# Attention's exponentials and mask products over two groups at once, with scores made four groups ahead

### What is the reference?

```python
def one_block(args):
    ...
    q_lat = jnp.einsum("bthd,chd->bthc", qb, w_uk)
    att = jnp.einsum("bthc,btkc->bthk", q_lat, c_sel).astype(jnp.float32) * B_HEAD_DIM ** -0.5
    att = jnp.where(valid[:, :, None, :], att, -jnp.inf)
    p = jax.nn.softmax(att, axis=-1).astype(c_sel.dtype)
    o_lat = jnp.einsum("bthk,btkc->bthc", p, c_sel)
    return jnp.einsum("bthc,chd->bthd", o_lat, w_uv)
```

### What does the change do?

Banks 0 to 3 become two PSUM tensors of 1024 columns. One exponential and one mask product now cover two groups (a pair P = G // 2), in two slots of 1024 columns where there were four of 512. Scores are made four groups ahead. TensorE waits for the exponential and for the product once for two groups. ScalarE does the pair's exponential in the round of its odd group, VectorE the pair's product in the round of its even one; everything else keeps its round.

```diff
-    ps = [st.enter_context(nc.psum_tensor("ps%d" % i, [128, 512], F32)) for i in range(8)]
+    pw = [st.enter_context(nc.psum_tensor("pw%d" % i, [128, 1024], F32)) for i in range(2)]
+    ps = [pw[i // 2][:, i % 2 * 512:(i % 2 + 1) * 512] for i in range(4)]
+    ps += [st.enter_context(nc.psum_tensor("ps%d" % i, [128, 512], F32)) for i in range(4, 8)]
...
-    Es = [V((173 + s) * KB, [512], BF16) for s in range(4)]
-    PTs = [V((177 + s) * KB, [512], BF16) for s in range(4)]
+    Es = [V((173 + 2 * s) * KB, [1024], BF16) for s in range(2)]
+    PTs = [V((177 + 2 * s) * KB, [1024], BF16) for s in range(2)]
...
-    AHEAD = 3
+    AHEAD = 4
...
-            if G >= 4:
-                pe.wait_ge(a_E, G - 3)
+            if G >= 4 and G % 2 == 0:
+                pe.wait_ge(a_E, G // 2 - 1)
...
-            pe.wait_ge(v_PT, G + 1)
+            if G % 2 == 0:
+                pe.wait_ge(v_PT, G // 2 + 1)
             for k in range(4):
-                last = pe.matmul(ps[4 + B % 2][:, 0:129], lhsT=PTs[G % 4][:, k * 128:(k + 1) * 128], rhs=Vaug[h % 2][:, 4 * sg + k, :],
+                last = pe.matmul(ps[4 + B % 2][:, 0:129], lhsT=PTs[G // 2 % 2][:, (G % 2 * 4 + k) * 128:(G % 2 * 4 + k + 1) * 128], rhs=Vaug[h % 2][:, 4 * sg + k, :],
...
         for G in range(NG + 11):
-            if G < NG:
+            if G < NG and G % 2:
+                P = G // 2
                 act.wait_ge(p_QK, G + 1)
-                if G >= 4:
-                    act.wait_ge(v_PT, G - 3)
-                act.activation(out=Es[G % 4], in_=ps[G % 4][:, :], func=AF.Exp, scale=SCALE).then_inc(a_E, 1)
+                if P >= 2:
+                    act.wait_ge(v_PT, P - 1)
+                act.activation(out=Es[P % 2], in_=pw[P % 2][:, :], func=AF.Exp, scale=SCALE).then_inc(a_E, 1)
             p, c = pair_at(G - 3), chunk_at(G - 3)
             if c is not None and c % 2 == 0:
                 take_chunk(c)
...
         for G in range(NG + 8):
-            if G < NG:
-                h, i, sg = group(G)
-                o = 2 * i * (i + 1) + 4 * sg
-                dve.wait_ge(a_E, G + 1)
-                if G >= 4:
-                    dve.wait_ge(p_PV, G - 3)
-                dve.tensor_tensor(out=PTs[G % 4], in0=Es[G % 4], in1=MT[:, o:o + 4, :].rearrange("p a b -> p (a b)"), op=ALU.mult).then_inc(v_PT, 1)
+            if G < NG and G % 2 == 0:
+                P, o = G // 2, G % NH * 4
+                dve.wait_ge(a_E, P + 1)
+                if P >= 2:
+                    dve.wait_ge(p_PV, 2 * P - 2)
+                dve.tensor_tensor(out=PTs[P % 2], in0=Es[P % 2], in1=MT[:, o:o + 8, :].rearrange("p a b -> p (a b)"), op=ALU.mult).then_inc(v_PT, 1)
```

More of the change, by code:

```diff
@@ L80, in build_program @@
     identb = st.enter_context(nc.sbuf_tensor("identb", [128, 128], BF16))
-    ps = [st.enter_context(nc.psum_tensor("ps%d" % i, [128, 512], F32)) for i in range(8)]
-    psb = [p[:].bitcast(BF16) for p in ps]
+    pw = [st.enter_context(nc.psum_tensor("pw%d" % i, [128, 1024], F32)) for i in range(2)]
+    ps = [pw[i // 2][:, i % 2 * 512:(i % 2 + 1) * 512] for i in range(4)]
+    ps += [st.enter_context(nc.psum_tensor("ps%d" % i, [128, 512], F32)) for i in range(4, 8)]
+    psb = [p[:, :].bitcast(BF16) for p in ps]
     def V(off, shape, dt):
@@ L761, in pe_program @@
                 piece(piece_at(G))
-        pe.wait_ge(a_E, NG)
+        pe.wait_ge(a_E, NG // 2)
         pe.wait_ge(v_On, 128)
```

### What did one profiled run look like?

How to read it: one execution, slowest core, us unless ns; L and a number is a source line. 1 busy time by engine, 2 the same in 40 slices (tenths; PEclk the granted TensorE clock), 3 DMA queues, 4 the chain that set the end, 5 groups by cost and what they waited for, 6 DMA issues and landing times.

```text
span 2902.7 us, 54383 instructions; the slowest of 8 cores (2876.0 to 2902.7 us)
## 1 busy us (share of the span) xinstructions
PE 2764.1 (95%) x18770; PEld 1436.3 (49%) x18770; DVE 1400.1 (48%) x2566; ACT 1162.5 (40%) x2081; POOL 167.3 (6%) x141
## 2 busy tenths in 40 slices
PE   4999999999999899999999999979999999999998
PEld 2554333333334348888888444434444444444443
DVE  3771587769595938888877332232012112101115
ACT  4771577778875137777788100022000000000002
POOL 1110000000000000000000000000000000000000
PEclk9999999999999999999999999989999999999999
DMA  8668244457656952323121999936747666473792
GB/s 210 186 156 143 50 71 77 80 96 110 97 99 123 194 145 46 75 46 75 31 75 13 175 151 172 174 59 73 86 67 80 79 81 84 59 87 54 84 113 116
DMA packets 297094, 289.91 MB, mean 100 GB/s; under 512 B 44800, under 2 KB 261888, under 8 KB 289920
## 3 DMA queue, kind: packets, MB, share of 16 engines
q0 software_dynamic: 215264, 147.43, 42.2%
q1 hardware_dynamic: 81568, 139.00, 16.6%
HBM read 383.49 MB, written 50.33 MB: 149 GB/s over the span
## 4 chain that ended last, share of the span: by engine, by line
PE 89%; DMA 3%; DVE 3%; ACT 2%; issue 2%; another core or an unknown queue 1%; DVEq 0%; POOL 0%; ACTq 0%; POOLq 0%; SPq 0%
PE ps L106 50%; PE ps L605 14%; PE ps L734 4%; PE ps L602 4%; PE ps L556 4%; PE ps L704 4%; PE ps L722 4%; PE ps L619 3%; DMA arena<-w_in 2%; PE ps L639 2%; PE ps L533 1%; DMA arena<-w_ob 1%; ACT arena L983 1%; DVE arena L1122 1%
## 5 line engine op out<-in xcount | busy, mean ns | idle before, releaser
L106 PE MATMUL ps<-arena 128*128 128x512 bf16 (+1 forms) x8256 | 1503.4, 340 | 23.8 <-DMA arena<-w_out 15.0
L106 PEld LDWEIGHTS ps<-arena 128*128 128x128 bf16 x8256 | 732.9, 98 | 760.5 <-issue 35.1
L605 PE MATMUL ps<-arena 128*128 128x512 bf16 x2048 | 473.8, 385 | 11.4 <-ACT arena L918 5.1
L1122 DVE TENSOR_SCALAR_CACHE_REDUCE arena<-arena 128x512 bf16<-128x512 f32 (+7 forms) x160 | 418.0, 2613 | 19.8 <-DVE arena L1116 1.3
L936 ACT ACTIVATE arena<-ps,arena 128x512 bf16<-128x512 f32 x576 | 360.6, 693 | 147.9 <-PE ps L619 126.5
L983 ACT ACTIVATE arena<-ps 128x512 bf16<-128x512 f32 x576 | 339.1, 599 | 105.2 <-PE ps L722 80.8
L1013 ACT ACTIVATE arena<-ps 128x512 f32<-128x512 f32 x88 | 52.5, 597 | 795.9 <-PE ps L106 795.9
L1304 DVE TENSOR_TENSOR arena<-ps,arena 128x512 bf16<-128x512 f32 x88 | 60.9, 692 | 542.7 <-PE ps L106 542.7
L605 PEld LDWEIGHTS ps<-arena 128*128 128x128 bf16 x2048 | 192.3, 99 | 261.9 <-issue 58.2
L1229 DVE TENSOR_TENSOR arena<-arena 128x512 bf16<-128x512 bf16 x576 | 234.5, 420 | 63.5 <-ACT arena L983 45.5
L734 PE MATMUL ps<-arena 128*128 128x129 bf16 x2304 | 230.2, 222 | 11.1 <-DVE arena L1229 9.7
(11 more groups left out here) (138 smaller groups left out, 1640.0 us busy)
## 6 DMA issues: line engine op xcount, KB each, us to landing
arena<-w_in POOLq DMA_DIRECT2D x22, 2048.0 KB, 22.7
arena<-x_all SPq DMA_DIRECT2D x38, 1024.0 KB, 6.7
arena<-w_ff_gate POOLq DMA_DIRECT2D x22, 1024.0 KB, 17.0
arena<-w_ff_up POOLq DMA_DIRECT2D x22, 1024.0 KB, 21.5
arena<-w_ff_down POOLq DMA_DIRECT2D x12, 1536.0 KB, 21.9
g_s<-arena SPq DMA_DIRECT2D x64, 256.0 KB, 5.1
arena<-g_s SPq DMA_DIRECT2D x64, 256.0 KB, 9.6
v_s<-arena SPq DMA_DIRECT2D x32, 256.0 KB, 3.8
```

What stands on the lines that cost most here:

```text
L106: last = pe.matmul(out, lhsT=lhsT(kc), rhs=rhs(kc), start=kc == 0, stop=kc == n - 1)
L605: mm = pe.matmul(ps[6 + u % 2][:, :], lhsT=WF[u // 8 % 2][:, kc, c * 128:(c + 1) * 128], rhs=xnT[:, kc, th * 512:(th + 1) * 512], start=kc ...
L1122: dve.tensor_scalar(out=Mtm[:, 0:nk], in0=sc[:, 0:nk], scalar1=mid[:, c], scalar2=0.0, op0=ALU.is_gt, op1=ALU.add, accum_out=cnt[:, cc]).t ...
```

### What were the times without the change?

| what | before |
|---|---|
| median of 3 runs (lowest to highest) | 2896.47 us (2893.66 to 2896.97) |
| the profiled execution's own time | 2903.78 us |
| its span, slowest core | 2902.7 us |
| busy over the span: PE, DVE, ACT | 2764.1, 1400.1, 1162.5 us |
| scores' matmuls (L722), first and last start | 1077.7 and 1608.4 us |
| busy from 1400 to 1500 us: PE, DVE, ACT | 97.54, 77.16, 80.10 us |
| granted TensorE clock from 1200 to 1600 us | 1.00 |

### Faster or slower?

Slower: a run takes 2.2% more time than it did.

The changed kernel took 2965.41 us against 2896.72 us before: 1.0225 times as long, with a 95% interval of 1.0186 to 1.0264, so 2.3% slower, about +65 us (+54 to +76).

The account below looks back on a forecast made before the run. TensorE was taken to bound the attention stage. Stalls of 45 us, turned outputs 3 and shortened rounds 3, less 6 for waits saved, made +45 us: 2941 us, 2908 to 2968 in 8 of 10.

Parts of the forecast that it names:

- TensorE bounds the stage, and ScalarE's saving is off the path: Attention stage: TensorE stands only 11.1 us before PV, exponentials wait 80.8 us for scores; ScalarE's some 45 us save no time.
- The chain: Pair's last scores to first PV: copy wait 1.17, copy 0.59, exponential 1.04, product 0.8; 3.85 us against 2.93 due.
- stalls behind ScalarE's chunks: Late first PV after ScalarE's chunks end at positions 1, 11, 29 and 33 of a head: 45 us in all.
- the finished output turned at position 13: Outputs turned at positions 3 and 13 come right after a stall and add perhaps 3 us together.
- a pause, where the rounds are shorter: Attention rounds shortened by pauses were to add 3 us more.
- 60 stalls of 0.75 us: 4 x 15 stalls behind chunk copies, about 0.75 us each with overlap of neighbours and ScalarE's instructions: 45 us.
- 6 us of others: Additions beside the 45 us of stalls: 3 us for turned outputs, 3 us for rounds shortened by pauses.
- A small term: Deduction of 6 us: the 9.7 us of present waits for the mask product, partly saved, and half the semaphore waits.
- The opposite case: Wide instructions overlap more, no PV is late, 9.7 us and some issue time go: 2885 us; faster given 0.09.

### Why was the prediction right, and where it was off?

The forecast was a slowdown of 45 us, to 2941 us (2908 to 2968). Measured were 2965 us, near the top of that range; by the ratio it is +65 us. Of these, 56 are in the attention stage, from the first to the last scores' matmul (531.2 us before, 587.1 after).

**The main cause.** Two things come together. The change put the exponential of a pair of groups in ScalarE's program behind the copy of the chunk of keys or values that TensorE ends in the very round in which it makes the pair's last scores, three rounds before the pair's first PV (product times V). And it made the exponential one instruction of 1.03 us and the mask product one of 0.69 us, where 0.60 and 0.42 us stood. ScalarE takes its instructions in order (in a stall of head 12 finished scores waited 1.24 us for their exponential behind such a copy), so the copy, both wide instructions and PV lie end to end, and PV comes late. With the exponential of the changed kernel put one round earlier, ahead of those copies, and nothing else touched, the stage fell from 587.1 to 543.4 us and the kernel from 1.0225 to 1.0057 times the time before. That is 43.7 of the 55.9 us. With the two exponentials of a pair kept narrow but both in that same late round the stage was 554.5 us, and with scores four groups ahead alone 527.8. So against the latter the late place costs 26.7 us, the width 15.6, and both together 59.3.

**Waiting at copies is not the loss.** ScalarE stood 140 us at copies of unfinished chunks, where it stood 9. But with scores four groups ahead alone it stood 110.5 us there, and that kernel ran at 0.9968 times the time before. Only the lateness at PV and at the banks counts.

**TensorE bounds the stage, and ScalarE's saving is off the path: right.** The exponentials fell from 339.1 to 293.4 us (45.7 us; forecast about 45), the products from 234.5 to 198.3 us, and the time rose. Not all of it is the merging's: with scores four ahead alone the narrow exponentials already take 314.1 us, so the merging itself saved 20.7.

**The chain: right in its parts and in place.** Forecast was copy, wide exponential, product, PV, ending 3.85 us after the start of the round in which the pair's last scores are made (the terms of that sum make 3.87), so some 0.9 us late, for which 0.75 us was put in the sum. In a stall of head 12 the round's scores start at 1530.21 and PV at 1533.88, so 3.67 us; it was ready at 1533.24, so 0.64 late. The single durations were 1.03 us for the exponential (forecast 1.04) and 0.69 for the product (0.80). Forecast were stalls behind ScalarE's chunks at positions 1, 11, 29 and 33 among the 36 groups of a head, that is at PV of groups 4, 14, 32 and the next head's 0. In head 12 the PV matmuls (L737) that waited for the product (L1232) were these, the changed kernel's timeline from 1529 to 1562 us:

```profile
1529.55 0.40 PE L737 MATMUL ps<-arena 128*128 128x129 bf16 x4 [0.48 <-DVE arena L1232]
...
1533.88 0.40 PE L737 MATMUL ps<-arena 128*128 128x129 bf16 x4 [0.47 <-DVE arena L1232]
...
1543.87 0.40 PE L737 MATMUL ps<-arena 128*128 128x129 bf16 x4 [0.48 <-DVE arena L1232]
...
1545.90 0.40 PE L737 MATMUL ps<-arena 128*128 128x129 bf16 x4 [0.52 <-DVE arena L1232]
...
1556.82 0.40 PE L737 MATMUL ps<-arena 128*128 128x129 bf16 x4 [0.29 <-DVE arena L1232]
...
1561.18 0.40 PE L737 MATMUL ps<-arena 128*128 128x129 bf16 x4 [0.48 <-DVE arena L1232]
```

They are groups 0, 4, 14, 16, 28 and 32. A row's 0.47 is less than the 0.64 above because the matmuls before it are still counted as busy. Group 16 is a stall by the finished output turned at position 13, also named; the one turned at position 3 didn't show before PV. Group 28 follows a pause, where the rounds are shorter; those were put at 3 us in all.

**The count and the size of the stalls: off both ways.** The sum had 60 stalls of 0.75 us and 6 us of others. By the trace TensorE stood 81 times before PV for the product, 0.45 us on the mean (36.2 us; 18 times and 9.7 us before). So there were more stalls than forecast, and shorter ones. By the weight loads, which come ahead of their matmuls, the idle before PV rose by 40.7 us, against a forecast net of 45. That the two are so close owes something to this.

**Where it was off: the sum had no term for banks 6 and 7.** Half chunks, pieces of the gated MLP and turned outputs use these banks in turn, and ScalarE and VectorE free them in programs that now wait longer at each exponential. The weight loads of pieces and of half chunks of keys stood 11.0 us more than before (32.4 against 21.4), for which the forecast had nothing. Head 12 shows one, right behind the stall of group 4, where the half chunk's matmul (L706) waits for VectorE's copy of a chunk (L1167):

```profile
1534.25 0.68 DVE L1167 CAST arena<-ps 128x512 bf16<-128x512 f32 x1
...
1535.29 0.38 PE L706 MATMUL ps<-arena 128*128 128x512 bf16 x1 [0.56 <-DVE arena L1167]
```

TensorE had ended that chunk at 1533.07, but VectorE had the late product to do first (1533.04 to 1533.73) and behind it an output to scale. With the exponential one round earlier the same loads stood 23.9 us, only 2.5 more than before, so most of the 11.0 comes with the late place. With the narrow exponentials put in the late place, it is pieces, not PV, that wait most (28.7 us against 18.7), and with the wide product cut in two 19.0 us less idle before PV moved the stage by only 4.4. The bank waits and the 40.7 us before PV leave 4.2 of the stage's 55.9 us; these, and the 9 us between the stage and the timed 65, aren't placed.

**A small term that no run bears out.** The sum took off 6 us, for present waits before PV saved and for fewer semaphore waits. No run separates the two; the idle before PV that was there to be saved grew from 15.3 to 56.0 us. What did help is another part of the change: scores four groups ahead, alone, run at 0.9968 times the time before (3.4 us of it in the stage).

**The opposite case**, that wide instructions overlap and release early enough for no PV to be late, held not even with the exponential in its early place: the stage was 543.4 us, 15.6 more than with narrow instructions and scores equally far ahead, with PV waiting 15.3 us for products (8.0 there). These are what the width costs, with its two slots for four. Which of the exponential, the product and the slots makes them wasn't tried.

### What carries over to other kernels?

Before two instructions of an off-path engine are merged, look at what its program has between the moment the operands are ready and the merged instruction: as its instructions go in order, it waits at every copy in between, and the merged one also holds back the first half until the second is done. Work out the chain from operands to consumer in rounds of the bounding engine, with the copies in it, and compare it with the rounds that there are. If it fits, as with narrow instructions and scores four ahead, waits at copies cost nothing (110.5 us of them here). If it doesn't, place the merged instruction where the operands are ready, the copies behind it. Count the buffers that the same engine frees too: they wait behind the same instruction, and shortening one stall may only uncover theirs.

### What did the runs show of the hardware?

A wide exponential saves ScalarE little over two narrow ones that run back to back. In the kernel before, in the last head (ScalarE's timeline, L983 is the exponential):

```profile
1598.61 4.82 ACT L983 ACTIVATE arena<-ps 128x512 bf16<-128x512 f32 x9 [0.92 <-PE ps L722]
```

Nine take 4.82 us, 0.54 us each and not 0.60, so two narrow ones in such a row take about 1.07 us against 1.03 for one of 1024 columns. Over the whole kernel the exponentials keep ScalarE busy for 339.1 us before, 314.1 with scores four groups ahead alone, 308.0 with narrow ones in pairs, and 293.4 for the wide ones. With scores four ahead alone 576 of 608 ns each would be 350 us, so they overlap there. So most of the 45.7 us saved can be had without merging. The Trainium skill, "ScalarE: Activation LUTs", section "What ACT_TABLE_LOAD costs", gives an activation with immediate scale and bias 186 ns and 0.833 ns a column, and an overlap of about 93 ns between neighbours. By its figures two estimates are 612 and 1039 ns for 512 and 1024 columns. The traces have 599 and 1028 ns, so they agree within some 2%, and an overlap of 0.07 us in the row above (nine times 0.60 less 4.82, over eight) is of that order.

VectorE's product grew less than in proportion: 420 ns for 512 columns, 688 for 1024, so 0.52 ns for each further column.
